# mLSTM normaliser stored as rows, and HGRN keys transposed ahead of the values

### What is the reference?

```python
# HGRN2, per head, in chunks of the tokens (t, j inside the chunk)
G = cumsum(logf); k = -expm1(logf)
o = (A(q, decay, k) @ v) + (q * exp(G)) @ S          # A: causal scores
S_new = exp(GL) * S + (k * exp(GL - G)).T @ v

# mLSTM, per head (D = 256)
C_new = dec * C + (wC * k).T @ v                     # 256 x 256
n_new = dec * n + sum_j(wC * k)                      # 256: the normaliser
h = num / max(abs(den), exp(-m_t))
# outputs: y, and the new S, C, n, m and the last 3 rows ahead of the
# convolution, for the prompt and for the 16 samples
```

### What does the change do?

In the HGRN slots the transposes of the keys (kdT) come directly after the query projection and ahead of the values (hi), in TensorE's program, in the ring of banks and in VectorE's program. The product that makes the next head's first keys moves from slot u = 3 (ahead of the queries) to slot u = 4 (after the values). The sample state rounds get a wait on the values of their slot. In the mLSTM part the prompt's normaliser column is copied beside the 16 samples' columns in `ncol` (now 17 per half), transposed with them, and stored as two rows of 128 values, one head later than before, the last after the final output store; before, it was stored as a column of 256 single values. The 16 stores of `ocs` per head become 3.

```diff
@@ -409,7 +409,7 @@
             h_bank_use += [("ga", 0)] * (n == 8) + [("gt", 0), ("gt", 1)] * (n == 11)
             h_bank_use += [(kind, 0) for kind, slot in (("g1", 3), ("g2", 5), ("g3", 6), ("g4", 7), ("g5", 10)) if slot == n]
             gates_of_slot = [(kind, m) for m in t_work(n) for kind in ("hf", "hz")]
-            own = [("hq", n), ("hi", n), ("kdT", n)]
+            own = [("hq", n), ("kdT", n), ("hi", n)]
             h_bank_use += [("mu", 0, 0), ("mu", 0, 1), ("mu", 1, 0)] * (n == 35) + [("mz", 0, 0), ("mz", 0, 1)] * (n == 38)
             h_bank_use += own + gates_of_slot if n % 5 == 4 else gates_of_slot + own
             h_bank_use += [("bt", 0, 0)] * (n == 36) + [("cv", 0, 0), ("cv", 0, 1)] * (n == 38)
@@ -557,6 +557,7 @@
 
             m = 5 * h + 4
             e.wait_ge(s["kx_g"], h + 1)
+            e.wait_ge(s["qv_v"], 2 * m + 2)
             e.wait_ge(s["S_v"], 16 * (h + 1))
             if 4 * h + rnd:
                 e.wait_ge(s["Ss_v"], 4 * h + rnd)
@@ -677,6 +678,7 @@
                             pe_h_one(e, "hf", m)
                             pe_h_one(e, "hz", m)
                         pe_h_hq(e, n)
+                        pe_h_kdT(e, n)
                         pe_h_hi(e, n)
                     else:
                         for m in t_work(n):
@@ -703,13 +706,14 @@
                         pe_m_wide(e, "mz", 0, 0, 1).then_inc(s["mz_p"])
                         pe_m_wide(e, "mz", 0, 1, 1).then_inc(s["mz_p"])
                     pe_h_hq(e, n)
+                    pe_h_kdT(e, n)
                     pe_h_hi(e, n)
                 else:
                     pe_h_hq(e, n)
+                    pe_h_kdT(e, n)
                     pe_h_hi(e, n)
                 if n >= 2 and u != 4:
                     pe_h_ss(e, n - 2)
-                pe_h_kdT(e, n)
                 if u == 4:
                     for m in t_work(n):
                         pe_h_one(e, "hf", m)
@@ -956,9 +960,8 @@
                 if u == 2 and h < 7:
                     dve_h_scan(e, h + 1, 0)
                     dve_h_scan(e, h + 1, 1)
-                if u == 3 and h < 7:
-                    dve_h_kt(e, h + 1, 0)
                 dve_h_qt(e, n)
+                dve_h_kdt(e, n)
                 if u == 0 and h:
                     dve_h_states(e, h - 1, 2)
                 if n == 35:
@@ -966,7 +969,8 @@
                 dve_h_vtok(e, n)
                 if u == 0 and h:
                     dve_h_states(e, h - 1, 3)
-                dve_h_kdt(e, n)
+                if u == 4 and h < 7:
+                    dve_h_kt(e, h + 1, 0)
                 dve_h_At(e, n)
             dve_m_k(e, 0)
             dve_h_mix(e, NH - 2)
@@ -1210,7 +1214,7 @@
         to1 = AR.alloc(128, (4, 258), BF16)
         rowm32 = AR.alloc(64, (16,), F32); mhalf = AR.alloc(128, (4,), F32); st4 = AR.alloc(128, (8,), F32)
         Z2 = pair((2, 188))
-        nout = AR.alloc(32, (128,), F32); nob = AR.alloc(128, (2, 16), BF16); gnold = AR.alloc(128, (2, 16), F32); ncol = AR.alloc(128, (2, 16), F32)
+        nout = AR.alloc(34, (128,), F32); nob = AR.alloc(128, (2, 16), BF16); gnold = AR.alloc(128, (2, 16), F32); ncol = AR.alloc(128, (2, 17), F32)
         Cgq2 = pair((2, 257)); Cgb2 = pair((2, 257))
         smzs1 = AR.alloc(128, (2, 64), BF16)
         muX_off = 2 * 2112 - 520
@@ -1376,6 +1380,7 @@
                 e.memset(tos2[i][:, 256:258], 0.0)
                 e.memset(Z2[i], 0.0)
             e.memset(to2[1][:, :, 256:258], 0.0)
+            e.memset(ncol, 0.0)
             e.memset(mhalf, -0.5).then_inc(s["pz_g"])
 
         def sp_m(e):
@@ -1388,11 +1393,13 @@
             sp_h_rb(e, 7)
             for hm in range(4):
                 e.wait_ge(s["mut_v"], 2 * hm + 1)
-                for b in range(16):
-                    e.dma_start(out=ocs[b, :, hm * 256:(hm + 1) * 256], in_=mutok[b * 4 + 1:b * 4 + 4, :]).then_inc(s["st_oc"], 16)
+                for t in range(3):
+                    e.dma_start(out=ocs[:, t, hm * 256:(hm + 1) * 256], in_=mutok[t + 1:64:4, :]).then_inc(s["st_oc"], 16)
                 e.wait_ge(s["ns_v"], 4 * hm + 4)
                 for kc in range(2):
-                    e.dma_start(out=ons[:, hm, kc * 128:(kc + 1) * 128], in_=nout[kc * 16:(kc + 1) * 16, :]).then_inc(s["st_ons"], 16)
+                    e.dma_start(out=ons[:, hm, kc * 128:(kc + 1) * 128], in_=nout[kc * 17:kc * 17 + 16, :]).then_inc(s["st_ons"], 16)
+                if hm:
+                    sp_m_onp(e, hm - 1)
                 if hm < 3:
                     e.dma_start(out=ntok, in_=sn[:, hm + 1, :]).then_inc(s["ld_n"], 16)
                 for r in range(16 * hm, 16 * hm + 16):
@@ -1412,12 +1419,16 @@
                         sp_o_step(e, r - 60)
                 e.wait_ge(s["C_v"], 16 * (hm + 1))
                 e.dma_start(out=oCp[hm].rearrange("(kc p) v -> p kc v", p=128), in_=Cst[:, :, 0:256]).then_inc(s["st_oC"], 16)
-                e.dma_start(out=onp[hm].rearrange("(kc p) -> p kc", p=128), in_=Cst[:, :, 256], allow_slow_non_contiguous=True).then_inc(s["st_oC"], 16)
+
+        def sp_m_onp(e, hm):
+            e.dma_start(out=onp[hm].rearrange("(kc p) -> kc p", kc=2), in_=nout[16:34:17, :]).then_inc(s["st_ons"], 16)
 
         def sp_m_end(e):
-            e.wait_ge(s["st_oc"], 16 * 17 * 4)
-            e.wait_ge(s["st_oC"], 128)
-            e.wait_ge(s["st_ons"], 128)
+            e.wait_ge(s["ns_v"], 18)
+            sp_m_onp(e, 3)
+            e.wait_ge(s["st_oc"], 16 * 4 * 4)
+            e.wait_ge(s["st_oC"], 64)
+            e.wait_ge(s["st_ons"], 192)
             for c in range(3):
                 e.wait_ge(s["st_C%d" % c], 16 * (22 if c == 0 else 21))
 
@@ -1672,6 +1683,9 @@
                     pe_m_wide(e, "mu", f + 1, 0, 0).then_inc(s["mu_p"])
                 if it == NM + 1:
                     pe_o_tile(e, 4)
+                    e.wait_ge(s["ns_v"], 17)
+                    e.wait_ge(s["ho_v"], 64)
+                    pe_m_ncol(e)
                 if chunks:
                     pe_m_chunk(e, n, 0)
                 early = back and not chunks
@@ -1697,7 +1711,7 @@
                     pe_m_wide(e, "mz", f, 1, 1).then_inc(s["mz_p"])
                 if back and not chunks:
                     e.wait_ge(s["ns_v"], 4 * bh + 3)
-                    e.transpose(out=bO[0:32, 128:256], in_=ncol.rearrange("p kc b -> p (kc b)"), identity=ident32).then_inc(s["ns_p"])
+                    pe_m_ncol(e)
                 if chunks:
                     pe_m_chunk(e, n, 1)
                 if front and j != 1:
@@ -1740,6 +1754,9 @@
                         pe_m_muT(e, f)
                     if sample:
                         pe_m_mo(e, f + 1, 0)
+
+        def pe_m_ncol(e):
+            e.transpose(out=bO[0:34, 128:256], in_=ncol.rearrange("p kc b -> p (kc b)"), identity=ident32).then_inc(s["ns_p"])
 
         def pe_m_T(e, p):
 
@@ -1932,7 +1949,7 @@
             U = bUT.rearrange("p (a b) -> p a b", a=2)[:, :, 0:257]
             if j == 1 and i == 0:
                 if hm:
-                    e.wait_ge(s["st_oC"], 32 * hm)
+                    e.wait_ge(s["st_oC"], 16 * hm)
                     e.wait_ge(s["C_v"], 16 * hm)
                 e.tensor_copy(out=Cst, in_=U)._wait_ge(s["mU_p"], c + 1).then_inc(s["C_v"])
             else:
@@ -2053,9 +2070,13 @@
                     dve_m_t1(e, outs(it)[0])
                 if back and not chunks:
                     e.wait_ge(s["ns_v"], 4 * bh + 2)
-                    e.tensor_tensor(out=ncol, in0=bO[:, 64:96].rearrange("p (kc b) -> p kc b", kc=2), in1=gnold, op=ALU.add)._wait_ge(s["ns_p"], 3 * bh + 2).then_inc(s["ns_v"])
+                    if bh:
+                        dve_m_nlast(e, bh)
+                    e.tensor_tensor(out=ncol[:, :, 0:16], in0=bO[:, 64:96].rearrange("p (kc b) -> p kc b", kc=2), in1=gnold, op=ALU.add)._wait_ge(s["ns_p"], 3 * bh + 2).then_inc(s["ns_v"])
                 if it == NM + 1:
+                    dve_m_nlast(e, 4).then_inc(s["ns_v"])
                     dve_o_tile(e, 4)
+                    dve_m_nout(e, 4)
                 if chunks:
                     dve_m_chunk(e, n, 0)
                     dve_m_kx(e, n, 1)
@@ -2063,9 +2084,7 @@
                 for p in outs(it)[1:] if early else outs(it):
                     dve_m_t1(e, p)
                 if back and not chunks:
-                    if bh:
-                        e.wait_ge(s["st_ons"], 32 * bh)
-                    e.tensor_copy(out=nout, in_=bO[0:32, 128:256])._wait_ge(s["ns_p"], 3 * bh + 3).then_inc(s["ns_v"])
+                    dve_m_nout(e, bh)
                     dve_m_kx(e, n + 1, 0)
                 if chunks:
                     for i in (1, 2):
@@ -2102,6 +2121,17 @@
                     if it == NM:
                         dve_o_tile(e, 3)
 
+        def dve_m_nlast(e, bh):
+
+            e.wait_ge(s["C_v"], 16 * bh)
+            e.wait_ge(s["ns_p"], 3 * bh)
+            return e.tensor_copy(out=ncol[:, :, 16], in_=Cst[:, :, 256])
+
```

(7 more changed lines are left out.)

### What did one profiled run look like?

The page is one execution under the profiler, slowest core; times in us unless marked ns, Lnnn a source line. Parts: engine busy times, 40 slices in busy tenths (PEclk is TensorE's granted clock), DMA queues, the critical chain, the costliest instruction groups (busy, mean ns, idle before and its releaser), DMA issues.

```text
span 972.3 us, 21122 instructions; the slowest of 8 cores (954.1 to 972.3 us)
## 1 busy us (share of the span) xinstructions
PE 821.9 (85%) x6598; PEld 493.3 (51%) x6698; DVE 610.8 (63%) x1294; ACT 516.1 (53%) x1008; POOL 255.5 (26%) x395
## 2 busy tenths in 40 slices
PE   1277999979899998888996799879987799799996
PEld 1234666555555656554654455545554456444442
DVE  4276667776666767755676567655775376666654
ACT  2268748586968769455554255525553355322221
POOL 2161020304131331425333213331343233301000
PEclk9989899999999999899999899979998899999998
DMA  9996323425284354523345423532353656847742
GB/s 166 215 237 117 59 47 89 104 75 135 90 169 92 89 105 108 155 70 118 106 103 139 68 87 99 131 100 69 106 116 91 112 135 152 196 152 97 228 153 107
DMA packets 80088, 116.40 MB, mean 120 GB/s; under 512 B 6458, under 2 KB 64350, under 8 KB 77936
## 3 DMA queue, kind: packets, MB, share of 16 engines
q1 hardware_dynamic: 69600, 88.29, 31.5%
q0 software_dynamic: 9232, 26.24, 17.1%
q10 hardware_dynamic: 1152, 0.52, 0.2%
HBM read 105.46 MB, written 35.81 MB: 145 GB/s over the span
## 4 chain that ended last, share of the span: by engine, by line
PE 59%; issue 12%; DVE 12%; ACT 7%; DMA 4%; POOL 3%; another core or an unknown queue 1%; DVEq 0%; SPq 0%; ACTq 0%; POOLq 0%
DMA arena<-xp 4%; PE bD L2236 3%; PE bA L2236 3%; PE bC L546 3%; PE bC L2236 3%; PE bB L2236 3%; PE bD L1510 3%; PE bA L546 3%; PE bD L546 2%; PE bA L1510 2%; PE bB L1510 2%; PE bB L546 2%; PE bC L1510 2%; DVE mixT L921 2%; PE bC L1546 2%
## 5 line engine op out<-in xcount | busy, mean ns | idle before, releaser
L1941 DVE SCALAR_TENSOR_TENSOR arena<-arena,gbc,bUT 128x514 f32<-128x514 f32 x60 | 44.9, 749 | 58.3 <-PE bUT L1603 58.1
L1953 DVE SCALAR_TENSOR_TENSOR arena<-arena,gbc,bUT 128x512 f32<-128x512 f32 x64 | 47.6, 743 | 48.9 <-PE bUT L1625 48.8
L492 POOL TENSOR_TENSOR arena<-arena 64x1024 bf16<-64x1024 bf16 x8 | 15.1, 1887 | 188.1 <-DVE arena L1025 188.1
L1805 ACT ACTIVATE arena<-arena 128x256 bf16<-128x256 f32 x64 | 26.7, 417 | 68.8 <-DVE arena L1946 68.1
L1466 POOL TENSOR_TENSOR mixT<-arena 128x512 bf16<-128x512 f32 (+1 forms) x40 | 38.9, 993 | 53.2 <-DVE arena L2157 53.0
L997 DVE SCALAR_TENSOR_TENSOR arena<-arena,bUT 128x128 f32<-128x128 f32 x120 | 41.6, 347 | 17.8 <-PE bUT L596 7.3
L1496 POOL TENSOR_TENSOR arena<-arena 128x4 f32<-128x4 f32 (+1 forms) x20 | 18.8, 942 | 128.3 <-DVE arena L2007 128.3
L1436 POOL CAST arena<-arena 128x512 bf16<-128x512 f32 x64 | 39.9, 623 | 43.1 <-DMA arena<-sC 42.9
L810 ACT ACTIVATE arena<-arena 128x128 bf16<-128x128 f32 x128 | 44.5, 395 | 10.6 <-DVE arena L997 7.7
L546 PE MATMUL bA<-hT,wbuf 128*128 128x512 bf16 (+1 forms) x193 | 42.8, 359 | 8.1 <-DVE hT L220 3.5
L546 PE MATMUL bC<-hT,wbuf 128*128 128x512 bf16 (+1 forms) x209 | 44.9, 351 | 5.0 <-DVE hT L220 2.4
(11 more groups left out here) (496 smaller groups left out, 2178.2 us busy)
## 6 DMA issues: line engine op xcount, KB each, us to landing
arena<-sC SPq DMA_DIRECT2D x64, 256.0 KB, 2.8
oCs<-arena SPq DMA_DIRECT2D x64, 256.0 KB, 3.1
mixT<-rsd SPq DMA_DIRECT2D x8, 1056.0 KB, 7.9
wbuf<-xp SPq DMA_DIRECT2D x16, 512.0 KB, 5.1
wbuf<-w_h POOLq DMA_DIRECT2D x12, 512.0 KB, 7.8
ohs<-arena SPq DMA_DIRECT2D x6, 1024.0 KB, 5.1
arena<-xp SPq DMA_DIRECT2D x10, 512.0 KB, 12.2
hT<-w_out POOLq DMA_DIRECT2D x8, 512.0 KB, 9.1
```

Of the source, the lines that this page charges most:

```text
L1941: e.scalar_tensor_tensor(out=Cst, in0=Cst, scalar=gbc[:, 4 * (j - 1) + i, hm:hm + 1], in1=U, op0=ALU.mult, op1=ALU.add)._wait_ge(s["mU_p"] ...
L1953: e.scalar_tensor_tensor(out=Cin[r % 3], in0=Cin[r % 3], scalar=gbc[:, 16 + b, hm:hm + 1], in1=bUT.rearrange("p (a b) -> p a b", a=2)[:, : ...
```

### How long did it take before?

| | |
|---|---|
| time, median of 3 | 969.21 us (968.75 to 971.53) |
| profiled execution, its own time | 973.89 us |
| its span, slowest core | 972.3 us (cores 954.1 to 972.3) |
| TensorE matmul busy | 821.9 us (85%) |
| VectorE busy | 610.8 us (63%) |
| ScalarE busy | 516.1 us (53%) |
| GpSimd busy | 255.5 us (26%) |
| TensorE in the chain that ended last | 59% |
| granted TensorE clock, slowest core | 0.960 |
| stores of `ocs` between 520 and 972 us | 48 issues of 3 KB |
| stores of `onp` (line 1415) | 4, median issue 539 ns, the last at 879.9 us |

### Did it help?

The kernel needs nearly the same time, 0.41% less.

The changed kernel takes 967.86 us (963.41 to 971.27, 20 runs), the kernel before, timed beside it, 971.88 us. The ratio is 0.9959, with a 95% interval of 0.9945 to 0.9974: faster by 4.0 us, where 9.2 us had been forecast (960.0 us, between 954.5 and 966.5 us). Medians here are over all executions of a kernel, while a ratio and its interval leave out those in which the cores of one die ran at a lower granted clock, so a ratio need not be the quotient of the medians beside it. The profiled execution took 971.27 us, with a span of 969.7 us.

A forecast was written before the change was run, and what follows sets the result against it. TensorE was taken to bound the HGRN slots: 11 us of key-copy waits plus 2.2 us earlier, 70 to 75% kept (about 9.3 us), plus 0.5 us for the key product, less about 0.5 us: 960.0 us, between 954.5 and 966.5 us.

The forecast's parts named there:

- The wait for the copy of the transposed keys goes: State matmuls opening HGRN slots 1 to 4: their wait of about 0.55 us for the key copy disappears, 13 us in all.
- 70 to 75% of that wait stays saved, about 9.3 us: HGRN slots: of 13 us, about 9.3 us is kept; waits on the tanh's bank and the value sum may take the rest.
- the bank freed by the tanh: HGRN slots: value projections now take a PSUM bank that the gates' tanh frees, one reason for counting only 70 to 75%.
- Moving the key product gives 0.5 us: HGRN: the 1.28 us product leaves the busy fourth slot for the short sample slot, gaining perhaps 0.5 us.
- the prediction's worst case: Seven head changes: moved product and bank order cost TensorE 1.5 us more than saved each; row store trails; 973 us.
- The mLSTM side is worth little: mLSTM part: quicker stores release nothing and SyncE's fewer issues lie beside the path.
- a cost of about 0.5 us: The new tiny copies and the last row store at the end together cost about 0.5 us.
- the first state copy: mLSTM head start: this copy's wait ends with TensorE's matmul, 4.0 us in three cases, not with a store.
- The last row store costs nothing much: End of the kernel: the last row store and the new tiny copies together cost about 0.5 us.

### Why the gain was less than half of what was predicted

**The main cause.** In heads 0 to 6 another chain sets when TensorE gets its next PSUM bank on the way to slots 1 and 2, and the change makes nothing in it shorter: GpSimd's decay of the sample states and its next product, VectorE's second key product, which they hold up, then ScalarE. Its first tanh behind the key product frees a bank on the way to slot 1 in heads 1 and 2; the next tanh, 8.69 us of ScalarE without a gap later, frees one on the way to slot 2. What the new order saves ahead of these points is waited out there. Summed over these heads, the steps from the scores of slot 0 to those of slot 2 took 138.5 us before and 139.4 us after: none of the saving arrived. In heads 3 to 6 the step from slot 1 to slot 2 grew from 10.3 to 11.0 us: the decay starts later (10.7 instead of 10.1 us after slot 4's scores), the product overlaps it longer and takes 1.95 us instead of 1.32 us, and TensorE waits 1.45 us instead of 0.45 us (core 4, head 4). With GpSimd's decay held until the key product was done, and nothing else altered in the changed kernel, the steps to slot 2 took 129.6 us, that one step 10.1 us, and the kernel 956.69 us where the one before took 970.60 us (ratio 0.9854, 0.9808 to 0.9900). So this chain sets the stretch. That run's gain of 10.0 us in heads 0 to 6 is not the missing saving, however: in head 2 the product took 5.08 us already before the change (5.30 us after, 1.28 us with the decay held). How much the held decay gives without the change was not measured. That the decay starts later because values and state rounds now stand behind the transposes is read from the program, not tested by itself.

**The wait for the copy of the transposed keys goes: right.** It was 12.9 us with issue, as a mean of the cores, and none of it is left; 3.1 us came back as waits for the value sum.

**70 to 75% of that wait stays saved, about 9.3 us: the step that failed.** The prediction took a wait on TensorE's own path to count in full unless another took its place, and named the bank freed by the tanh, but set only about a quarter aside for it and for the value sum. The waits for that tanh grew from 4.5 to 12.2 us, and all waits together from 28.6 to 29.4 us. The HGRN half alone gave 966.11 us against 970.82 us (0.9969, 0.9940 to 0.9999), about 3 us. The new order without the moved key product shortened heads 0 to 6 by only 1.3 us in the trace (293.1 to 291.8 us).

**Moving the key product gives 0.5 us: open.** With the product put back into slot 3, heads 0 to 6 took 2.2 us more: moved, it saves 5.0 us in the steps to slots 3 and 4 and costs 2.9 us in those to the next head, where it delays ScalarE's tanh, as the prediction's worst case feared. But up to slot 39 the kernel with the product put back took 328.1 us and the changed one 328.7 us, and its time (0.9944, 0.9913 to 0.9975) is not told from the changed kernel's.

**Missed: head 7.** The prediction had no term for it. The gates of a next head are missing there and mLSTM projections share the ring of banks, so the new order makes the values of slots 38 and 39 wait 1.7 us each for ScalarE's mLSTM work. With head 7 alone in the old order, slots 35 to 39 took 23.4 us instead of 26.0 us, the mean of five cores at 26.6 us, whose granted clock was 0.78 in the last step, and three at 25.0 us, where it was 1.00. About 1.0 us of this comes back before the first chunk. The kernel took 963.06 us against 970.82 us (0.9935, 0.9905 to 0.9964), an interval that overlaps that of the changed kernel.

**The mLSTM side is worth little: wrong by its own run, with the cause open.** The prediction had a cost of about 0.5 us there; this half alone took 965.45 us against 970.82 us, 0.9951 (0.9926 to 0.9976). The prediction argued from the first state copy, which waits for TensorE; it did not look at the loads of the sample states, which SyncE issues behind the stores. In the traces chunks 47 to 60, the last head, took 88.2 us with cores from 84.6 to 95.0 us before, and 85.5 us with cores from 85.1 to 86.0 us with the rows of the normaliser alone. On the longest core GpSimd waited 7.9 us for a load of a sample's state, and TensorE behind it. But the kernel with the HGRN half alone, whose mLSTM program is that of before, took 86.4 us, and the kernel with the rows alone (1.0000, 0.9978 to 1.0023, on another chip) and that with the fewer stores alone (0.9995, 0.9957 to 1.0034) showed no gain that can be measured. Whether the gain needs both, or depends on the chip, and what delayed the load, is open.

The Trainium skill's page "DMA: Bandwidth & Descriptors", in its section "Specifications", says that DMA needs transfers of at least 512 B for its full rate and that smaller ones are read, modified and written. By that rule the store of 256 single values is the slow one. The traces agree in that the 16 stores issued behind it for the last head took up to 11.8 us, and at most 6.4 us without it; no timing here shows it by itself.

**The last row store costs nothing much: right.** From the last chunk to the end it is 107.4 us before and 107.6 us after.

### What carries over to other kernels?

Before a wait on the busiest engine is counted as saved, ask what releases the next bank or buffer that it takes: where an engine works towards that release without a gap from a start that the change does not move, time saved ahead of the release is waited out. A change of order in a ring of buffers changes every release four places on, so the ends of a loop, where other uses share the ring, are costed apart from its middle. An engine with idle time can still stretch an instruction on the critical chain: in the changed kernel, one wait that moved GpSimd's product behind VectorE's gained 10 us in heads 0 to 6, more than the whole change.

### What did the runs show of the hardware?

VectorE's product of two f32 tensors in SBUF (128x1088) took 1.28 us alone. Started while GpSimd worked on its own two-tensor product, it ended 1.15 us after GpSimd's did, whether that meant 1.32, 1.95 or 5.30 us: of its 1.28 us hardly any was done by the time GpSimd's instruction ended. It then held up the next one: GpSimd's product of line 484 took 5.26 us behind it and 4.22 us with the key product out of the way. The other way round, GpSimd's key product (line 492) went from 1.89 to 2.88 us in the seven heads where VectorE's moved product started just ahead of it (2.76 us in the mean of all eight), and back to 1.89 us with that product put back into slot 3. The Trainium skill's page "GPSIMD Engine Reference", section "Specifications", says that GpSimd shares its SBUF interfaces with VectorE and that they contend when a VectorE instruction has two SBUF inputs. The traces agree, with the numbers above.

On ScalarE a load of an activation table took 1.28 us, and the instruction behind it started within 0.02 us of its end (283.27 + 1.28 = 284.55, the next at 284.56). Three of them stand in the chain that limits heads 0 to 6.

TensorE's granted clock also moves the time between executions. At the change to head 7 the changed kernel's core 0 had a granted clock of 0.50 (1.2 GHz) from 388 to 392 us:

```profile
388.00:392.00 4.00, 4.00 (x14) 1.35 (x12) 2.22 (x4) 1.65 (x4) 0.00 (x0) 0.50 0.79 189
```

(Columns: stretch, length, busy time with count of PE, PEld, DVE, ACT and POOL, granted clock, DMA share, GB/s.) Eight matmuls of 128x512 that started in this stretch took 3.59 us and the next eight, from 392.17 us on, 2.80 us. On core 0 of the HGRN half alone the same two groups took 3.17 and 1.90 us: the granted clock had risen sooner, with 0.83 from 388 to 392 us. From slot 34 to slot 35 the one took 13.3 us and the other 11.8 us, with the same program.
